# Norm weights of queries and keys multiplied on GpSimd instead of VectorE

### Which function is being tuned?

```python
def rms_norm(x, g):
    xf = x.astype(jnp.float32)
    y = xf * lax.rsqrt(jnp.mean(xf * xf, axis=-1, keepdims=True) + EPS)
    return (y * g.astype(jnp.float32)).astype(x.dtype)

# in each layer
    conv_out = conv_module(conv_in, ...)            # GLU, depthwise conv (31 taps, 512 channels), LayerNorm, w_pw2
    q = rms_norm((cq @ w_uq).reshape(..., N_HEADS, QK_DIM), q_norm_g)        # 8 heads of 96
    k = rms_norm(concatenate([k_nope, broadcast(krope)], axis=-1), k_norm_g)
    q, k = rope_heads(q, rows, cols), rope_heads(k, rows, cols)              # latent tokens only
    k, v = concatenate([k, k_ctx]), concatenate([v, v_ctx])                  # latent tokens read context too
    att = attend(q, k, v) @ lp['w_o']
    g_conv, g_att = split(sigmoid(gates))
    x = x + gate1 * ((g_conv * conv_out + g_att * att) @ lp['w_out'])
    ...                                              # then the mixture of experts
```

### What does the change do?

The products of queries and keys with their norm weights move from VectorE to GpSimd. VectorE counts `rows_divided` up when it has divided the queries, and again for the keys; GpSimd waits for it, multiplies tile by tile in place, and counts `rows_gained` up; VectorE waits for that before it rotates. The steps that held the products stay in the sequence with their taps and their split.

```diff
--- before.py
+++ after.py
@@ -655,6 +655,8 @@
         pv_done = sem("pv_done")
         probs_scaled = sem("probs_scaled")
         context_scaled = sem("context_scaled")
+        rows_divided = sem("rows_divided")
+        rows_gained = sem("rows_gained")
         sums_inverted = sem("sums_inverted")
         merged = sem("merged")
         ex_in = sem("ex_in")
@@ -849,6 +851,17 @@
                 wait_taken(pool, l, "latT", 2)
                 pool.dma_start(ckv_out[l], ckvT[:, 0:CTX]).then_inc(ckv_stored, 16)
                 pool.dma_start(kr_out[l], kr[:, 0, :]).then_inc(ckv_stored, 16)
+
+                def row_gain(rows, tiles, name):
+                    gain = pf(name).unsqueeze(1).broadcast_to([P, H, QK])
+                    for t in range(tiles):
+                        m = nc.gpsimd.tensor_tensor(rows[:, t, :, :], rows[:, t, :, :], gain, ALU.mult)
+                    m.then_inc(rows_gained, 1)
+
+                pool.wait_ge(rows_divided, l * 2 + 1)
+                row_gain(q, TT, "q_norm")
+                pool.wait_ge(rows_divided, l * 2 + 2)
+                row_gain(k, KT, "k_norm")
 
                 for i in LATENT_SCORES:
                     pool.wait_ge(sums_inverted, l * len(LATENT_SCORES) + (LATENT_SCORES.index(i) + 1))
@@ -2035,15 +2048,11 @@
                     dve.wait_ge(head_rooted, l + 1)
                     chain(nc.vector.reciprocal(head_r, head_r))
                     for t in range(TT):
-                        mark(vt(q[:, t, :, :], q[:, t, :, :], bc_head(head_r[:, t * 8:t * 8 + 8], QK), ALU.mult))
-
-                def gain_queries():
-                    dve.wait_ge(dve_order, count[0])
-                    for t in range(TT):
-                        mark(vt(q[:, t, :, :], q[:, t, :, :], bc_row(pf("q_norm"), H), ALU.mult))
-
-                def rotate_rows(rows):
-                    dve.wait_ge(dve_order, count[0])
+                        m = vt(q[:, t, :, :], q[:, t, :, :], bc_head(head_r[:, t * 8:t * 8 + 8], QK), ALU.mult)
+                    m.then_inc(rows_divided, 1)
+
+                def rotate_rows(rows, n):
+                    dve.wait_ge(rows_gained, l * 2 + (n + 1))
                     chain(rotate(rows[:, 1, :, :], 0))
                     rotate(rows[:, 2, :, :], 1).then_inc(qk_ready, 1)
 
@@ -2052,16 +2061,11 @@
                     dve.wait_ge(qk_ready, l * 2 + 1)
                     for t in range(KT):
                         r8 = head_r[:, 24 + t * 8:32 + t * 8]
-                        mark(vt(k[:, t, :, 0:NOPE], k[:, t, :, 0:NOPE], bc_head(r8, NOPE), ALU.mult))
-                        mark(vt(k[:, t, :, NOPE:QK], bc_row(kr[:, t, :], H), bc_head(r8, ROPE), ALU.mult))
-
-                def gain_keys():
-                    dve.wait_ge(dve_order, count[0])
-                    for t in range(KT):
-                        mark(vt(k[:, t, :, :], k[:, t, :, :], bc_row(pf("k_norm"), H), ALU.mult))
-
-                steps = [None, divide_queries, gain_queries, lambda: rotate_rows(q), divide_keys, gain_keys,
-                         lambda: rotate_rows(k), None]
+                        vt(k[:, t, :, 0:NOPE], k[:, t, :, 0:NOPE], bc_head(r8, NOPE), ALU.mult)
+                        m = vt(k[:, t, :, NOPE:QK], bc_row(kr[:, t, :], H), bc_head(r8, ROPE), ALU.mult)
+                    m.then_inc(rows_divided, 1)
+
+                steps = [None, divide_queries, None, lambda: rotate_rows(q, 0), divide_keys, None, lambda: rotate_rows(k, 1), None]
                 for c in range(KD):
                     if steps[c] is not None:
                         steps[c]()
```

### What does the profiler show before the change?

One profiled execution on the slowest core, in us unless ns is written; L12 is line 12 of the kernel. 1 busy time (PEld: TensorE's weight loads), 2 busy tenths in 40 slices (PEclk: granted clock), 3 DMA queues, 4 the chain that ended last, 5 costly groups with the idle time before them and its releaser, 6 DMA issues.

```text
span 961.1 us, 15265 instructions
## 1 busy us (share of the span) xinstructions
PE 910.4 (95%) x5862; PEld 769.2 (80%) x5862; DVE 752.4 (78%) x1253; ACT 509.6 (53%) x728; POOL 55.6 (6%) x46
## 2 busy tenths in 40 slices
PE   3999999989999899999989999997899989999997
PEld 1898889857988778888869979995589977888886
DVE  4666999785854899888867579997768568997895
ACT  4543732456422678657656355316663257774772
POOL 1000000053000000000010000001600000000000
PEclk9999999999999999999999999999999999999999
DMA  9943557401655699859927544531123247994961
GB/s 369 420 181 144 204 188 314 164 1 58 248 183 213 235 347 363 340 190 366 371 81 319 188 154 174 216 137 44 45 94 128 87 170 278 374 366 171 348 264 66
DMA packets 29305, 206.72 MB, mean 215 GB/s; under 512 B 3440, under 2 KB 3472, under 8 KB 4656
## 3 DMA queue, kind: packets, MB, share of 16 engines
q1 hardware_dynamic: 28944, 204.81, 55.9%
q0 software_dynamic: 288, 0.92, 0.2%
HBM read 203.98 MB, written 1.74 MB: 214 GB/s over the span
## 4 chain that ended last, share of the span: by engine, by line
PE 68%; DVE 19%; ACT 6%; issue 3%; DMA 2%; POOL 0%; ACTq 0%; SPq 0%; DVEq 0%
PE ps L898 51%; DVE z L1959 3%; PE ps L909 3%; DVE w_lo L761 3%; DVE w_lo L766 2%; PE ps L876 2%; PE ps L1331 2%; ACT w_hi L755 2%; DMA ring<-wpre 2%; PE ps L885 2%; PE ps L1068 1%; PE ps L1157 1%; PE ps L1400 1%; PE ps L1401 1%; ACT w_hi L1719 1%
## 5 line engine op out<-in xcount | busy, mean ns | idle before, releaser
L766 DVE TENSOR_TENSOR w_lo<-ring,w_hi 128x2048 fp32r<-128x2048 f32 (+1 forms) x100 | 224.1, 2248 | 25.0 <-ACT w_hi L1719 24.5
L898 PE MATMUL ps<-h_hi,w_hi 128*128 128x384 f32 x576 | 198.0, 344 | 3.1 <-DVE gates L2185 1.1
L1719 ACT ACTIVATE w_hi<-ring 128x2048 fp32r<-128x2048 f32 x96 | 183.2, 1915 | 29.4 <-PE ps L898 29.4
L898 PE MATMUL ps<-h_hi,w_lo 128*128 128x384 f32 x576 | 193.6, 336 | 0.0
L898 PE MATMUL ps<-h_lo,w_hi 128*128 128x384 f32 x576 | 193.5, 336 | 0.0
L761 DVE TENSOR_TENSOR w_lo<-ring,w_hi 128x2048 fp32r<-128x2048 f32 x46 | 105.0, 2290 | 24.7 <-ACT w_hi L755 24.5
L898 PEld LDWEIGHTS ps<-h_hi,w_hi 128*128 128x128 f32 x576 | 108.1, 188 | 16.2 <-issue 10.6
L898 PEld LDWEIGHTS ps<-h_lo,w_hi 128*128 128x128 f32 x576 | 108.2, 188 | 0.0
L898 PEld LDWEIGHTS ps<-h_hi,w_lo 128*128 128x128 f32 x576 | 108.1, 188 | 0.0
L898 PE MATMUL ps<-w_hi,hg_hi 128*128 128x512 f32 x256 | 103.4, 404 | 0.6 <-DVE w_lo L766 0.6
L1959 DVE SCALAR_TENSOR_TENSOR z<-u,par,z 128x399 f32<-128x399 f32 x180 | 103.2, 632 | 0.9
(11 more groups left out here) (293 smaller groups left out, 1456.3 us busy)
## 6 DMA issues: line engine op xcount, KB each, us to landing
ring<-wpre SPq DMA_DIRECT2D x96, 1024.0 KB, 6.8
ring<-wmoe SPq DMA_DIRECT2D x96, 1024.0 KB, 6.6
x_out<-x SPq DMA_DIRECT2D x4, 384.0 KB, 2.3
x<-x SPq DMA_DIRECT2D x1, 768.0 KB, 4.6
x<-x SPq DMA_DIRECT2D x2, 384.0 KB, 5.4
par<-par_in POOLq DMA_DIRECT2D x2, 367.5 KB, 7.0
const<-const_in SPq DMA_DIRECT2D x1, 314.0 KB, 6.0
ckv_out<-ckvT POOLq DMA_DIRECT2D x2, 64.0 KB, 3.7
```

The costliest lines, as they stand in the source:

```text
L766: return nc.vector.tensor_tensor(out, whole, leading.bitcast(F32), ALU.subtract)
L898: m = mm(out, a, b, start=(start and i == 0 and j == 0), stop=(stop and i == n - 1 and j == 2))
L1719: af(w_hi[m % MOE_PLACES], slot(moe_slot(l, m)), ACT.Copy).then_inc(split_hi, 1)
```

### How long did it take before?

| | |
|---|---|
| time, median of 3 runs | 980.71 us |
| the profiled execution's own time | 962.89 us |
| its span | 961.1 us |
| TensorE busy | 910.4 us (95%) |
| VectorE busy | 752.4 us (78%) |
| ScalarE busy | 509.6 us (53%) |
| GpSimd busy | 55.6 us (6%) |
| chain that ended last, by engine | PE 68%, DVE 19%, ACT 6%, issue 3%, DMA 2% |

### What did the forecast say?

TensorE was taken to bound the stage, nearly without idle time. VectorE's 6.1 us saved per layer, against 5.2 us of waits and two handoffs, left about 0.8 us in the second layer, nothing in the first: 980 us, range 973 to 988.

### Did it help?

Change in run time: +1.0%.

The change made the kernel about one per cent slower: the ratio to the kernel before is 1.0105, with a 95% interval of 1.0071 to 1.0140. Over 22 runs each the medians are 977.99 us after and 972.28 us before; the ratio is not that of these medians, because it leaves out the executions in which the chip granted a lower clock, and the kernel before had more of them. The profiled execution has a span of 968.8 us against 961.1 us, so 7.7 us more are there to be found.

The account below looks back on a forecast made before the run.

Parts of the forecast that it names:

- TensorE's gain in the second layer: Second layer's gate stage: 6.1 us saved on VectorE against 5.2 us of waits and two handoffs, gaining about 0.8 us.
- The step that failed: Beside VectorE's taps and splits: GpSimd loses four fifths of that time; VectorE waits 1.9 and 3.3 us before the rotations.
- The price of a product on GpSimd: Query and key tiles of 768: 1.43 us each at 1.87 ns per element, 4.3 us for queries, 5.7 us for keys.
- The way to slower: GpSimd shut out wholly while taps run, VectorE waiting all 10.0 us: 987 us; slower by over 1% had chance 0.09.
- Where a loss shows: End of VectorE's stage: a loss counts fully in the second layer, in the first only beyond 1.6 us.
- the slack of 1.6 us: First layer: VectorE finishes early and itself waits 1.63 us for TensorE, so a smaller loss there costs nothing.
- That VectorE's savings buy little: Both layers: VectorE's gain buys nothing in the first and at most 3.65 us in the second.
- The bound on the second layer: Second layer: at most 3.65 us can be gained, the time TensorE stands idle until VectorE has added up z.

### Why was the prediction wrong?

The prediction was 980 us against 980.71 us before, no change, with TensorE's gain in the second layer at 0.8 us, and it gave slower by over 1% a chance of 0.09. The kernel became slower by 1.05% (interval 0.71% to 1.40%). That its median of 977.99 us lies near 980 is luck: the 980.71 us were the median of three runs that all lay above the 972.28 us of 22 runs.

**The main cause.** Each of GpSimd's products keeps VectorE's two-input instructions from running for 1.60 us, while VectorE had done the same product in 0.87 us. Seven tiles a layer: 11.2 us lost on the taps, 6.1 us saved, 5.1 us a layer worse. It is shown by the timeline of the change (seven taps 3.90 us alone, 8.69 us beside three products, 10.30 us beside four), and by the run in which both engines multiply, where VectorE's stage ended 11.16 us later than before and the kernel took 1.021 times as long. With the products left out of both engines, in the order of the change, the kernel took 0.994 times the time of before, so the order is not to blame. Nor are the handoffs: VectorE never waited before a rotation in the trace of the change, and the 11.16 us are seven times 1.60 us, with nothing left over for them.

**The step that failed** was that "GpSimd seems to lose four fifths of the time in which VectorE reads two tensors", and that VectorE therefore only waits before the rotations, 1.9 and 3.3 us. It made the contention one-sided, with VectorE's taps and splits running on at full speed. In the trace of the change GpSimd had finished the queries at 130.03 us (123.58 + 6.45), and VectorE came to rotate them at 140.24. It was VectorE's taps that waited, 11.2 us a layer instead of 5.2. The row that misled was a GpSimd product of 2.35 us, 0.50 us longer than its twin, that started while a long split of VectorE was already running. GpSimd came second there and had to wait for the end of it, 0.54 us later (495.24 us and a spacing of 2.20 us, against 496.90). That row showed a wait for the rest of one instruction; it said nothing of who waits when short taps stand in a row and GpSimd is first. The Trainium skill, "SBUF — State Buffer", has the rule: by its section "Who interferes with whom" a VectorE instruction with two SBUF inputs contends with a GpSimd instruction that reads SBUF, and by "SBUF: two separate sides" whichever starts first holds the shared ports for all of its instruction. This case's trace agrees for products of two inputs (taps of 2.2 us around products of 1.60 us). For an instruction of GpSimd with one input it agrees only where VectorE was first (3.10 us instead of 1.24 beside a running split); such an instruction held a tap up for 0.30 us only.

**The price of a product on GpSimd** was put at 1.43 us, scaled from 1.85 us for 992 elements; it measured 1.60 us, by what it held up. Even with 1.43 us, taking turns would have cost 10.0 us a layer against 6.1 us saved, and the sum would have come out slower.

**The way to slower** that was named, GpSimd shut out wholly and VectorE waiting all 10.0 us, gave 987 us, about 6 us over the kernel before. That this is near the right size is luck, for the mechanism was the opposite one: GpSimd was not shut out, it got every second turn, and VectorE's wait was in the taps.

**Where a loss shows.** The prediction let a loss count fully in the second layer and only beyond the slack of 1.6 us in the first. In the first layer VectorE's last addition began 4.9 us later (184.69 instead of 179.82 us), and the kernel lost 3.5 us. Less the slack that makes 3.3 us, close to it, but the slack at the stage's end was not what decided: a late weight split stopped TensorE for 1.81 us in the middle of the gate products, behind that stop the granted clock was 0.83 for 10.25 us, which cost 1.73 us more, and at the stage's end VectorE still waited 0.22 us for TensorE. In the second layer VectorE's 5.1 us all reached the end of the stage, as predicted, but 1.3 us came back, because TensorE no longer ran at the lower clock behind its former wait of 3.65 us. The rest between the spans, 0.4 us, comes from the lower clock having been granted elsewhere in the two executions.

**That VectorE's savings buy little** was right: with the products gone altogether the kernel gained 0.6% (interval 0.2% to 1.0%), and in the first layer VectorE only waited 5.9 us for ScalarE's weight parts instead. The bound on the second layer, the 3.65 us that TensorE had waited, was somewhat low: it gained 5.0 us, as the 1.3 us of lowered clock behind that wait went with it.

### What carries over to other kernels?

Moving elementwise work with two tensor inputs from VectorE to GpSimd, beside VectorE work that also reads two tensors, is not parallel work: VectorE pays GpSimd's time for the product (here 1.60 us for 128 x 768) in place of its own (0.87 us). Where VectorE is idle there is nothing to hold up. Beside VectorE instructions with one input the price was not seen either, but that rests on two rows of the kernel before alone, and no run here moved work into such a place:

```profile
15.56 2.55 DVE L1887 RECIPROCAL rs<-rs 128x384 f32<-128x384 f32 x1 [2.48 <-ACT rs L1508]
...
498.19 2.55 DVE L1887 RECIPROCAL rs<-rs 128x384 f32<-128x384 f32 x1 [0.67 <-ACT rs L1508]
```

These reciprocals, with one input, ran beside GpSimd's products of 992 elements for 1.50 and 1.06 us. Both took 2.55 us, and the first product, that of 1.85 us, took no more than the second without its wait of 0.54 us (1.81 us).

A lengthened instruction in a trace shows who waited in that one meeting; before using it as a rate, ask which of the two had started first, and look for the same meeting the other way round.

### What did the runs show of the hardware?

- Two-input instructions of GpSimd and VectorE alternated strictly, one for one: products of 1.60 us with taps of 0.55 us, and halves of 0.76 us likewise. Cutting GpSimd's instruction in two changed VectorE's loss only from 11.2 to 10.7 us a layer.
- A GpSimd instruction with one tensor input cost VectorE 0.30 us of its 1.24 us. Why so little was not tried; the instruction differed in kind as well as in its inputs. It was itself held up by a running weight split (3.10 us instead of 1.24).
- A stop of TensorE of 1.81 us in the middle of dense matrix products was followed by 10.25 us at a mean granted clock of 0.83, and the wait itself was half of the loss. Where both engines multiplied, the same stop (1.80 us) was again followed by a mean of 0.83, over 10 us. The length of a stop did not tell whether this happens: behind stops of 2.88 and 3.64 us in the same execution, and behind one of 1.60 us with GpSimd's products in halves, the clock stayed at 1.00.
